# Eight weight slots in place of six, and two norm weights that share one buffer

### Which function is being tuned?

```python
def block(x):                                  # x: (8, 4096, 1024) f32
    h = x
    h = h + 0.5 * swiglu(rmsnorm(h, ffn1_norm), w1a, w3a, w2a)      # D_FF = 2816
    u = rmsnorm(h, mix_norm)
    u_pool, q, k, v, g = split(u @ w_in)                            # 512 columns each
    a = pool_mixer(u_pool, pool_w, pool_scale)                      # trailing means over 2, 4, 8, 16 tokens
    b = retention(q, k, v, g, ret_norm)                             # 4 heads of 128, chunks of 128
    h = h + concatenate([a, b]) @ w_out
    h = h + 0.5 * swiglu(rmsnorm(h, ffn2_norm), w1b, w3b, w2b)
    return rmsnorm(h, final_norm)
```

### Which lines change?

`NS` goes from 6 to 8, and SyncE's places in the stream that were written as 7, 9, 11 and 13 become NS + 1, + 3, + 5 and + 7. The buffers of the norm weights 2 (second FFN) and 3 (final norm) become one. ScalarE loads weight 2 into it at the start; SyncE then loads weight 3 after the last second-FFN normalisation of a pair and weight 2 again after the pair's final norm. VectorE waits for the load before each first use. The final norm of pair 2 comes after the second-FFN normalisation of pair 3, so these two pairs share one load of weight 3: three loads of each weight in all.

```diff
--- before.py
+++ after.py
@@ -23,7 +23,7 @@
 C = 128
 EPS = 1e-6
 NSTREAM = 80
-NS = 6
+NS = 8
 LAG = 3
 SCRATCH = 4096
 
@@ -66,7 +66,8 @@
         actT = sb("actT", [128, FH[0], 2 * T], BF)
         ring = [sb(f"ring{i}", [128, 2048], BF) for i in range(NS)]
         silu_t = [sb(f"silu{i}", [128, T], F32) for i in range(2)]
-        gain_t = [sb(f"gain{i}", [128, D], F32) for i in range(4)]
+        gain_t = [sb(f"gain{i}", [128, D], F32) for i in range(3)]
+        gain_t.append(gain_t[2])
         retg_b = sb("retg_b", [128, 512], F32)
         pscale_t = sb("pscale_t", [128, 4], F32)
         rope_t = sb("rope", [128, NTT, 128], F32)
@@ -791,9 +792,8 @@
                     e.dma_start(out=corr[:].rearrange("p g t -> p (g t)"), in_=c_corr).then_inc(c_sem, 16)
                     e.dma_start(out=kcos.rearrange("p (g c) -> p g c", g=4),
                                 in_=pool_wT.rearrange("g e c -> e g c")).then_inc(c_sem, 16)
-                if r in (14, 18):
-                    g = 2 + (r == 18)
-                    e.dma_start(out=gain_t[g][:], in_=gains[g].partition_broadcast(128)).then_inc(g_sem[g], 16)
+                if r == 14:
+                    e.dma_start(out=gain_t[2][:], in_=gains[2].partition_broadcast(128)).then_inc(g_sem[2], 16)
             for r, (f, sub) in enumerate(units_of(1)):
                 silu(0, 0, f, sub)
                 if 11 <= r < 15:
@@ -883,6 +883,8 @@
             def scale2(ti, tt):
                 p, sub = divmod(ti, 2)
                 e.wait_ge(s_h, h_wout(ti, 1, tt))
+                if sub == 0 and tt == 0:
+                    e.wait_ge(g_sem[2], 16 * (min(p, last - 1) + 1))
                 scale(norm_no["n2", ti], hbuf[p % 2][:, 4 * sub + tt, :], tt, 2)
 
             def norm1(ti, tt):
@@ -903,6 +905,8 @@
                 e.wait_ge(s_frt, i + 1)
                 if p > 0:
                     e.wait_ge(s_y, i - 7)
+                if row == 0:
+                    e.wait_ge(g_sem[3], 16 * (min(p, last - 1) + 1))
                 e.reciprocal(out=rstd[:, k:k + 1], in_=rt[:, k:k + 1]).then_inc(s_frstd, 1)
                 e.wait_ge(s_frstd, i + 1)
                 e.scalar_tensor_tensor(out=hbuf[hb][:, row, :], in0=hbuf[hb][:, row, :],
@@ -1116,8 +1120,7 @@
                 r = e.tensor_scalar(out=retg_b[:, hh * 128:(hh + 1) * 128], in0=retg_b[:, hh * 128:(hh + 1) * 128],
                                     scalar1=fac_t[:, hh:hh + 1], scalar2=None, op0=ALU.mult)
             r.then_inc(s_rg, 1)
-            for g in range(1, 4):
-                e.wait_ge(g_sem[g], 16)
+            e.wait_ge(g_sem[1], 16)
             for row in range(NR):
                 add_down(0, 0, 1, 0, row)
                 if row >= 4:
@@ -1311,6 +1314,14 @@
                 e.dma_start_transpose(out=xmT[:, :, tt * 128:(tt + 1) * 128],
                                       in_=xnb[:, tt, :]).then_inc(xT_sem[tt], 16)
 
+            def load_gain_final(p):
+                e.wait_ge(s_xnb, 4 * norm_no["n2", 2 * p + 1] + 4)
+                e.dma_start(out=gain_t[3][:], in_=gains[3].partition_broadcast(128)).then_inc(g_sem[3], 16)
+
+            def load_gain2(p):
+                e.wait_ge(s_y, NR * (p + 1))
+                e.dma_start(out=gain_t[2][:], in_=gains[2].partition_broadcast(128)).then_inc(g_sem[2], 16)
+
             def rows_x(kind, ti):
                 for tt in range(NTT):
                     transpose_x(kind, ti, tt)
@@ -1321,26 +1332,29 @@
 
             for row in range(NR):
                 load_x(0, row)
-            mix_from = {place[(*cover_key(i), F0[1] - 1)] + 11: i + 1 for i in range(0, NT, 2)}
+            mix_from = {place[(*cover_key(i), F0[1] - 1)] + NS + 5: i + 1 for i in range(0, NT, 2)}
             part_end = {place[(*cover_key(i), NF - 1)]: i for i in range(1, NT, 2)}
             for n in range(len(stream)):
                 s = n % NS
                 st, i, k = stream[n]
                 if n in mix_from:
                     rows_mix(mix_from[n])
-                if n - 7 in part_end:
-                    rows_x("n2", part_end[n - 7] - 1)
-                if n - 11 in part_end:
-                    rows_x("n2", part_end[n - 11])
-                if n - 13 in part_end and part_end[n - 13] + 1 < NT:
-                    rows_mix(part_end[n - 13] + 1)
-                if n - 7 == place[("a1", 0, NF - 1)]:
+                if n - NS - 1 in part_end:
+                    rows_x("n2", part_end[n - NS - 1] - 1)
+                if n - NS - 5 in part_end:
+                    i1 = part_end[n - NS - 5]
+                    rows_x("n2", i1)
+                    if i1 // 2 != last - 1:
+                        load_gain_final(i1 // 2)
+                if n - NS - 7 in part_end and part_end[n - NS - 7] + 1 < NT:
+                    rows_mix(part_end[n - NS - 7] + 1)
+                if n - NS - 1 == place[("a1", 0, NF - 1)]:
                     rows_x("n1", 2)
                     rows_x("n1", 3)
-                if n - 9 == place[("a1", 0, NF - 1)]:
+                if n - NS - 3 == place[("a1", 0, NF - 1)]:
                     rows_mix(0)
                 for p in range(last - 1):
-                    if n - 7 == place[("a2", p, NF - 1)]:
+                    if n - NS - 1 == place[("a2", p, NF - 1)]:
                         rows_x("n1", 2 * p + 4)
                         rows_x("n1", 2 * p + 5)
                 if n >= LAG and stream[n - LAG] not in folded:
@@ -1367,6 +1381,8 @@
                 if st == "a1" and i >= 2 and k < 4:
                     store_y(i - 2, 2 * k)
                     store_y(i - 2, 2 * k + 1)
+                if st == "a1" and i >= 2 and k == 4:
+                    load_gain2(i - 2)
                 if st == "a1" and i >= 2 and 5 <= k < 9:
                     load_x(i, 2 * (k - 5))
                     load_x(i, 2 * (k - 5) + 1)
```

### Where does the old version spend its time?

How to read it: one execution, slowest core, us unless ns; L and a number is a source line. 1 busy time by engine, 2 the same in 40 slices (tenths; PEclk the granted TensorE clock), 3 DMA queues, 4 the chain that set the end, 5 groups by cost and what they waited for, 6 DMA issues and landing times.

```text
span 2331.4 us, 33682 instructions; the slowest of 8 cores (2313.9 to 2331.4 us)
## 1 busy us (share of the span) xinstructions
PE 2277.5 (98%) x11208; PEld 1057.7 (45%) x11208; DVE 930.5 (40%) x1476; ACT 714.8 (31%) x1398; POOL 234.9 (10%) x295
## 2 busy tenths in 40 slices
PE   6999899999999999999999999999999999999998
PEld 3444344444444444444444444444444444444443
DVE  3223444245422273434532236434455434462224
ACT  3102363054210245215321124512534502631012
POOL 1000210130000030021000004003003003000000
PEclk9999999999999999999999999999999999999999
DMA  9977744553886878232442246533244233244122
GB/s 222 233 176 152 119 127 105 116 155 111 163 210 133 196 155 275 95 118 92 122 145 73 82 124 181 180 100 123 81 127 136 78 117 118 73 116 165 64 84 98
DMA packets 176613, 311.14 MB, mean 133 GB/s; under 512 B 102464, under 2 KB 107200, under 8 KB 176448
## 3 DMA queue, kind: packets, MB, share of 16 engines
q1 hardware_dynamic: 160656, 256.42, 35.5%
q0 software_dynamic: 13824, 49.85, 13.4%
q10 hardware_dynamic: 1968, 2.73, 0.5%
HBM read 277.00 MB, written 58.72 MB: 144 GB/s over the span
## 4 chain that ended last, share of the span: by engine, by line
PE 90%; DMA 4%; POOL 2%; issue 2%; DVE 1%; ACT 1%; SPq 0%; POOLq 0%; DVEq 0%; ACTq 0%
PE ps L332 52%; PE ps L347 23%; PE ps L358 6%; PE ps L533 5%; PE ps L367 2%; DMA xnT<-xnb 1%; DMA h<-x 1%; DMA ring<-wf 1%; DVE h L908 1%; POOL qs L1227 1%; POOL qsin L1225 1%; DMA xmT<-xnb 1%; POOL qsin L1224 0%; POOL qrot L1230 0%; PE ps L391 0%
## 5 line engine op out<-in xcount | busy, mean ns | idle before, releaser
L332 PE MATMUL ps<-xnT,ring 128*128 128x512 bf16 x5632 | 1234.7, 380 | 1.1 <-DVE xnT L914 1.1
L332 PEld LDWEIGHTS ps<-xnT,ring 128*128 128x128 bf16 x5632 | 548.5, 98 | 648.7 <-issue 5.5
L347 PE MATMUL ps<-ring,actT 128*128 128x512 bf16 x2816 | 610.6, 379 | 2.0 <-DVE h L930 2.0
L922 DVE TENSOR_TENSOR actT<-silu,ps 128x512 bf16<-128x512 f32 x352 | 241.9, 687 | 854.5 <-PE ps L332 745.6
L651 ACT ACTIVATE silu<-ps 128x512 f32<-128x512 f32 x352 | 210.2, 597 | 866.3 <-PE ps L332 864.8
L347 PEld LDWEIGHTS ps<-ring,actT 128*128 128x128 bf16 x2816 | 275.3, 98 | 334.7 <-issue 2.7
L930 DVE SCALAR_TENSOR_TENSOR h<-ps,h 128x512 f32<-128x512 f32 x256 | 176.7, 691 | 332.0 <-PE ps L347 331.7
L358 PE MATMUL ps<-ring,xmT 128*128 128x512 bf16 x1024 | 234.1, 381 | 19.0 <-DMA xmT<-xnb 8.2
L358 PEld LDWEIGHTS ps<-ring,xmT 128*128 128x128 bf16 x1024 | 97.6, 98 | 130.7 <-issue 25.4
L588 ACT ACTIVATE xnb<-h 128x1024 bf16<-128x1024 f32 x80 | 84.0, 1051 | 128.1 <-DVE h L930 54.3
L1208 POOL DMA_DIRECT2D ring<-wf x95 | 50.6, 535 | 721.1 <-PE ps L332 336.9
(11 more groups left out here) (75 smaller groups left out, 1038.2 us busy)
## 6 DMA issues: line engine op xcount, KB each, us to landing
ring<-scr SPq DMA_DIRECT2D x281, 512.0 KB, 4.0
ring<-wf POOLq DMA_DIRECT2D x95, 512.0 KB, 8.8
scr<-ring SPq DMA_DIRECT2D x80, 512.0 KB, 6.8
h<-x SPq DMA_DIRECT2D x32, 512.0 KB, 11.4
y<-h SPq DMA_DIRECT2D x32, 512.0 KB, 7.4
mix_t<-x SPq DMA_DIRECT2D x16, 512.0 KB, 5.8
gain<-gains ACTq DMA_DIRECT2D x4, 512.0 KB, 12.5
rope<-c_rope SPq DMA_DIRECT2D x8, 256.0 KB, 3.8
```

The costliest lines, as they stand in the source:

```text
L332: r = e.matmul(out=psum[2 * (u % 2) + half][:], lhsT=w[:, half, kc, :], rhs=xnT[:, kc, sub * T:(sub + 1) * T], start=(kc == 0), stop=(kc = ...
L347: r = e.matmul(out=psum[4 + row % 4][:], lhsT=actT[:, f, row * 128:(row + 1) * 128], rhs=w[:, m % 4, :], start=(f == 0), stop=(f == nf - 1))
L922: e.tensor_tensor(out=actT[:, f % FH[0], sub * T:(sub + 1) * T], in0=silu_t[u % 2][:], in1=psum[2 * (u % 2) + 1][:], op=ALU.mult).then_inc ...
```

### How fast was the old version?

| quantity | value |
|---|---|
| time, median of 3 | 2333.11 us (2330.82 to 2745.89) |
| profiled execution, its own time | 2332.94 us |
| its span on the slowest core (core 7) | 2331.4 us |
| spans of the 8 cores | 2313.9 to 2331.4 us |
| VectorE / ScalarE / GpSimd busy | 930.5 / 714.8 / 234.9 us |
| moved by DMA | 311.14 MB, mean 133 GB/s |

### Faster or slower?

New time over old: 0.9957, so close to no change.

| | before | after |
|---|---|---|
| time, median of all executions (13 each) | 2336.35 us | 2330.07 us |
| lowest time | 2330.82 us | 2321.82 us |
| profiled execution, its own time | 2332.94 us | 2325.74 us |
| its span on the slowest core | 2331.4 us | 2324.2 us |
| spans of the 8 cores | 2313.9 to 2331.4 us | 2307.8 to 2324.2 us |

The ratio is 0.9957, 95% interval 0.9944 to 0.997: 10 us less, between 7 and 13. It is taken only from executions in which no die ran at a markedly lower granted clock; the medians of the table hold the others too. The forecast was 2331 us, or 2 us less, within 2321 to 2341.

The account below looks back on a forecast made before the run. The prediction took TensorE to bound the kernel everywhere the change acts. Its sum was 2333.1 - 4 (weight waits) + 2 (norm-weight load and start) = 2331 us, 8 in 10 within 2321 to 2341.

Parts of the forecast that it names:

- TensorE bounds the kernel, and its 54 us of idle time are all that buffering can touch: Wherever the change acts: TensorE busy 2277.5 of 2331.4 us at full clock, leaving about 54 us idle; no matmul removed or added.
- At most 5.6 us of waiting for weights can go, likelier 3 to 5: TensorE's four waits, before 1000 us, for weight blocks GpSimd converts from f32: 5.6 us in all, the longest 1.6.
- The waits for a transposed tile and at the start stay: TensorE's larger waits, untouched by slots: 21.7 us for first normalised rows, 8.2 for a transposed tile, 4.9 for ScalarE.
- 1 us for the final norm's weight, landing in 12.5 us: Next-to-last pair: final norm follows its weight's request by some 11 us; VectorE waits once, PSUM banks cover most; 1 us added.
- 1 us at the start for two more conversions: At the kernel's start: two more weight conversions compete with the x loads, adding 1 us.
- SyncE's queue might hold weight loads behind its new waits: SyncE's ordered queue: two norm-weight loads cost 29 us each, giving 2389 us; called unlikely, 0.02 chance of slower by over 2%.
- the 4 us put down for them: In the sum: the saving on TensorE's waits for weight blocks, 4 us, from a likely 3 to 5.
- the 2 us of costs: In the sum: 1 us for the final norm's weight plus 1 us at the start for two more conversions.

### Why the kernel is 0.4% faster, and where the forecast was off

The main cause: on GpSimd, the requests for projection blocks 6 to 9 stood behind three rotations of q, each about 4.5 us long. On one core they were issued at 275.9 us, blocks 6 and 7 were needed from 281 us on, and TensorE waited 2.5 and 2.9 us. With eight slots, two of those requests fit ahead of the rotations, and these waits, 5.3 to 13.0 us in all on each core before, were gone on every core. With eight slots and the requests put back behind the rotations, 2.5 to 11.0 us of waits were back and the ratio was 0.9991 instead of 0.9957. So it is the place of the request that gives the gain. But the place alone is not enough: with the old six slots and two of the requests moved ahead of the second rotation, the waits for blocks were gone on six cores and 0.9 and 1.5 us on the others, and yet the ratio was 0.9995. The traces show two reasons, which no run separates. A request then waits for a slot and holds up the next rotation by 1.7 us (two issues and half a microsecond of waiting), and with what follows from it the cores needed some 3 to 5 us more from the first projection to the end than with eight slots. And the slowest cores of that run were two that waited 9.4 and 11.3 us for a transposed tile, which the requests do not touch.

- *TensorE bounds the kernel, and its 54 us of idle time are all that buffering can touch*: right on the bound, not on the idle time. No matmul changed, and nearly all the waits that went lie in the projection stages. But the core with 13.0 us of waits for blocks gained 17.4 us from the first projection to the end; the other 4.4 us go, by the slower matmuls behind those waits, to the lower clock.
- *At most 5.6 us of waiting for weights can go, likelier 3 to 5*: this is the step that failed. 5.6 us was read off the slowest core alone. The cores had 5.3 to 13.0 us, and a core with 13.0 us of it (2328.2 us) stood only 3 us below the slowest. The lower clock behind the waits was left out as well: four matmuls took 1.86 us instead of 1.02 after a wait of 2.9 us. From the first projection to the end, that core fell from 2071.2 to 2053.8 us. Over the executions that the ratios rest on, the median core fell by 13 us (2323.3 to 2310.1) and the slowest by 8 (medians 2332.3 and 2324.2).
- *The waits for a transposed tile and at the start stay*: right, and they are why the median core's 13 us did not all show. After the change the two slowest cores wait 11 us for the transposed tile of the first mixing norm. With the first normalisation of tile 3 and its transposes left out of the changed kernel, which takes a link out of the chain ahead of that tile, no core waited for it, and the ratio was 0.9915.
- *1 us for the final norm's weight, landing in 12.5 us*: mis-sized. The five reloads landed in a median of 5.3 us, the one that mattered 4.0 us after its issue at 2068.0 us, and its first use was at 2078.3 us, 10.3 us after the issue where the forecast had some 11 (its 0.21 us a matmul is 0.20 by the numbers that it divides). The 12.5 us came from the busy first 100 us of the span. Six slots with the shared buffer alone gave 0.9996, and eight slots with no reload at all the same 2053.8 us by core as with them: no cost shows.
- *1 us at the start for two more conversions*: not seen in the profiles. The first projection began at 253.8 to 261.9 us on the cores before and at 253.9 to 261.8 us after.
- *SyncE's queue might hold weight loads behind its new waits*: its longest wait for the final norm did grow, from 29.0 to 42.8 us, but TensorE waited for none of its weight loads.

The sum was thus 2 us where 10 (7 to 13) were measured; the time of 2330.07 us lies in the range because the range was wide against so small a term (the profiled execution, at 2325.74 us, lies in it too), and that it came within 1 us of the forecast is luck: the waits for blocks gave more than twice the 4 us put down for them, and the 2 us of costs did not show. What stays open: why the transposes land later on some cores than on others. Their landing took ScalarE's first wait to 14.2 us on a late core against 8.1 on one in time; no run varied the traffic beside them. It is not the change that brings this about: the slowest core before had such a wait of 15.9 us, and with six slots and the shared buffer one core had 14.0 us. That the late cores also got faster, from 2331 to 2324 us, was not tested by itself; on the one before, 5.6 us of waits for blocks went.

### What carries over to other kernels?

When the time is that of the slowest of several cores, read the waits of every core before sizing a term: the slowest core need not be the one with the longest wait of the kind that a change removes. A deeper ring helps only as far as the requests are issued; look at what the issuing engine computes between them, and put the requests ahead of it. Once one kind of lateness is gone, the next one sets the slowest core, and a gain of 13 us on the median core shows as 8 to 10.

### What did the runs show of the hardware that was not expected?

- TensorE's granted clock fell behind waits of 2 to 3 us (mean 0.83 over 20 us, with 2.48 and 2.85 us of waiting in it). With six slots and early requests, it fell behind one wait of 1.57 us that followed one of 0.47 us: 16 matmuls took 5.30 us instead of 3.61. On the same core a wait of 1.58 us in a later projection stage left them at 3.61 us.
- With nothing late, the same 2054 us of work repeats to 0.1 us from core to core (2053.7 to 2053.9 us on six cores after the change), with all eight running.
- A 512 KB load of a norm weight spread over 128 partitions landed in 4.0 us late in the changed kernel, and on the same core in 38.4 us when it was issued at 79.1 us; the 16 DMA engines are 99% busy there (0 to 100 us).
